# Gated delta rule on one core: transposed attention factors from transposed decays on VectorE, in place of TensorE transposes

### What does this kernel compute?

```python
def gated_delta_chunked(q, k, v, g, beta):
    ...
    g = jnp.cumsum(g.reshape(b, h, nc, CHUNK), axis=-1)
    diff = g[..., :, None] - g[..., None, :]
    decay = jnp.where(lower, jnp.exp(jnp.where(lower, diff, 0.0)), 0.0)
    a_mat = jnp.where(strict, jnp.einsum("bhncd,bhnsd->bhncs", k_beta, k) * decay, 0.0)
    t_mat = lax.linalg.triangular_solve(eye + a_mat, ...)
    ...
    qk = jnp.where(lower, jnp.einsum("bhncd,bhnsd->bhncs", q, k) * decay, 0.0)

    def step(state, inp):
        q_c, k_c, u_c, w_c, qk_c, dec_c = inp
        v_new = u_c - jnp.einsum("bhcd,bhdv->bhcv", w_c, state)
        o_c = (jnp.einsum("bhcd,bhdv->bhcv", q_c, state)
               + jnp.einsum("bhcs,bhsv->bhcv", qk_c, v_new))
        state = state * dec_c[..., None, None] + jnp.einsum("bhcd,bhcv->bhdv", k_c, v_new)
        return state, o_c
```

### What does the change do?

Three things change, all in `delta_scan`.

1. The product of queries and keys is computed with its operands exchanged, so that it comes out transposed (the product of keys with keys is symmetric and is not altered by this). The decays are computed a second time, transposed, straight into `qkT`: 20 more `scalar_tensor_tensor` of 104x104 on VectorE per head (the pieces `gapT`, with `reverse0` and the other direction's mask), then 4 exponentials of 104x520 on ScalarE (`expT`). The multiplication by the decays works in `qkT` in place of `dd`.
2. The pieces `T` are gone: 20 TensorE transposes and 5 ScalarE copies of 104x416 per head. The new pieces get places of their own (`gapT` 4 to 8, `expT` 8 to 10); no other place changes.
3. For head 0 alone, the squares of every second unit go to the PSUM banks `U_B` and `DS_B`, which no recurrence uses yet, and a unit's products wait for the copies of the unit two before, not one before.

```diff
-        TU = 2 * NCH // 4
-        t_mats = lambda u: [(m // NCH, m % NCH) for m in range(4 * u, 4 * u + 4)]
...
+        def powers_bank(h, i, d):
+
+            return (U_B, DS_B)[d] if h == 0 and i % 2 else NT_B[d]
...
@@ TensorE: prepare
-                        last = t.matmul(bank[:R, bank_of(h, x, g), j * R:(j + 1) * R], src[:, tk(c)], kT[:, s, tk(c)], start=True, stop=True)
+                        last = t.matmul(bank[:R, bank_of(h, x, g), j * R:(j + 1) * R], kT[:, s, tk(c)], src[:, tk(c)], start=True, stop=True)
                     pa.step(last, x, g)
-                for u in range(TU):
-                    yield a_place["T", u] if h else PLACES
-                    if u:
-                        aa.wait(t, h, "T", u - 1)
-                    else:
-                        va.wait(t, h, *FILLS[-1], 1)
-                    for j, (d, c) in enumerate(t_mats(u)):
-                        last = t.transpose(bank[:R, A_B, j * R:(j + 1) * R], dd[:, d, c, :], ident[:R, :R])
-                    pa.step(last, "T", u)
@@ TensorE: invert
+                    behind = i - (1 if h else 2)
+                    to, to_x = (powers_bank(h, i, d) for d in dirs)
                     if i == 0:
                         ab.wait(t, h, "n", 2)
                         vx.wait(t, h, "pc", 1)
-                    else:
-                        ab.wait(t, h, "NT", *powers[i - 1])
-                        ax.wait(t, h, "NT", *powers[i - 1])
+                    elif behind >= 0:
+                        ab.wait(t, h, "NT", *powers[behind])
+                        ax.wait(t, h, "NT", *powers[behind])
@@ TensorE: recur, before the first step
-                        aa.wait(t, h, "T", TU - 1)
+                        va.wait(t, h, *FILLS[-1], 1)
@@ VectorE: prepare
+                for d, x in pairs:
+                    for z in halves:
+                        yield a_place["gapT", d, x, z]
+                        if (d, x, z) == (*pairs[0], 0) and h >= 3:
+                            pr.wait_turn(v, h - 2)
+                        for c in few[x, z]:
+                            last = v.scalar_tensor_tensor(qkT[:, h % 3, d, c, :], gcr[:, d, tk(c)], sc[:, h % 4, d, GCT, c:c + 1], dmask[:, 1 - d, :],
+                                                          ALU.subtract, ALU.max, reverse0=True)
+                        va.step(last, "gapT", d, x, z)
...
-                        to = nt0[:R, s, d, cs(g), 0:R] if x == "kk" else dd[:, d, cs(g), :]
-                        ga.wait(v, h, "strict", d, half_of[g])
+                        if x == "kk":
+                            to = nt0[:R, s, d, cs(g), 0:R]
+                            ga.wait(v, h, "strict", d, half_of[g])
+                        else:
+                            to = qkT[:, h % 3, d, cs(g), :]
+                            aa.wait(v, h, "expT", d, half_of[g])
@@ ScalarE: prepare
+                    elif x == "expT":
+                        va.wait(a_, h, "gapT", *w, 1)
+                        some = qkT[:, s, w[0], hs(w[1]), :]
+                        aa.step(a_.activation(some, some, ACT.Exp, scale=-1.0), "expT", *w)
...
-                for u in range(TU):
-                    yield copy_place["T", u] if h else PLACES
-                    pa.wait(a_, h, "T", u)
-                    aa.step(a_.activation(qkT[:, s, :, :, :].rearrange("r d c t -> r (d c) t")[:, 4 * u:4 * u + 4, :],
-                                          bank[:R, A_B, 0:4 * R].rearrange("p (c w) -> p c w", w=R), ACT.Copy), "T", u)
```

More of the change, by code:

```diff
@@ L2779, in delta_scan @@
         FILLS = [("kk", 0), ("qk", 0), ("kk", 1), ("qk", 1), ("kk", 2), ("qk", 2)]
-        a_place = {('v', 0): 2, ('v', 1): 3, ('v', 2): 2, ('k', 0): 4, ('k', 1): 6, ('k', 2): 7, ('kk', 0): 11, ('qk', 0): 12, ('kk', 1): 13, ('qk', 1): 14, ('kk', 2): 15, ('qk', 2): 17, ('T', 0): 18, ('T', 1): 16, ('T', 2): 21, ('T', 3): 24, ('T', 4): 27, ('gap', 0, 0, 0): 1, ('gap', 0, 0, 1): 0, ('gap', 1, 0, 0): 0, ('gap', 1, 0, 1): 0, ('gap', 0, 1, 0): 1, ('gap', 0, 1, 1): 3, ('gap', 1, 1, 0): 1, ('gap', 1, 1, 1): 0}
+        a_place = {('v', 0): 2, ('v', 1): 3, ('v', 2): 2, ('k', 0): 4, ('k', 1): 6, ('k', 2): 7, ('kk', 0): 11, ('qk', 0): 12, ('kk', 1): 13, ('qk', 1): 14, ('kk', 2): 15, ('qk', 2): 17, ('gap', 0, 0, 0): 1, ('gap', 0, 0, 1): 0, ('gap', 1, 0, 0): 0, ('gap', 1, 0, 1): 0, ('gap', 0, 1, 0): 1, ('gap', 0, 1, 1): 3, ('gap', 1, 1, 0): 1, ('gap', 1, 1, 1): 0, ('gapT', 0, 0, 0): 4, ('gapT', 0, 0, 1): 4, ('gapT', 1, 0, 0): 5, ('gapT', 1, 0, 1): 5, ('gapT', 0, 1, 0): 6, ('gapT', 0, 1, 1): 7, ('gapT', 1, 1, 0): 8, ('gapT', 1, 1, 1): 8}
         d_place = {('y', 0): 8, ('y', 1): 9, ('y', 2): 10}
-        copy_place = {('exp', 0, 0): 3, ('v', 0): 2, ('exp', 1, 0): 0, ('v', 1): 3, ('exp', 0, 1): 1, ('v', 2): 0, ('exp', 1, 1): 0, ('k', 0): 4, ('k', 1): 6, ('k', 2): 7, ('T', 0): 16, ('T', 1): 18, ('T', 2): 23, ('T', 3): 26, ('T', 4): 27}
+        copy_place = {('exp', 0, 0): 3, ('v', 0): 2, ('exp', 1, 0): 0, ('v', 1): 3, ('exp', 0, 1): 1, ('v', 2): 0, ('exp', 1, 1): 0, ('k', 0): 4, ('k', 1): 6, ('k', 2): 7, ('expT', 0, 0): 8, ('expT', 1, 0): 9, ('expT', 0, 1): 9, ('expT', 1, 1): 10}
         fill_place = {('kk', 0): 11, ('qk', 0): 12, ('kk', 1): 13, ('qk', 1): 14, ('kk', 2): 15, ('qk', 2): 17}
@@ L2791, in delta_scan @@
         sum_place = {('P', 1, 0): 4, ('P', 1, 1): 1, ('P', 1, 2): 8, ('P', 2, 0): 7, ('P', 2, 1): 9, ('P', 2, 2): 11, ('P', 3, 0): 13, ('P', 3, 1): 14, ('P', 3, 2): 16, ('P', 4, 0): 13, ('P', 4, 1): 19, ('P', 4, 2): 20, ('P', 5, 0): 22, ('P', 5, 1): 17, ('P', 5, 2): 23, ('ym', 0): 24, ('ym', 1): 27, ('w', 0): 23, ('w', 1): 17, ('n', 0): 0, ('n', 1): 1, 'ms': 2, ('y', 0): 8, ('y', 1): 10, ('y', 2): 3}
-        pa = Plan(st.sem("pe_prepared"), [(x, g) for x in "vk" for g in range(NG)] + FILLS + [("T", u) for u in range(TU)])
+        pa = Plan(st.sem("pe_prepared"), [(x, g) for x in "vk" for g in range(NG)] + FILLS)
         half_of = (0, 1, 1)
@@ L2795, in delta_scan @@
         few = {(x, z): range(5 * x + 3 * z, 5 * x + 3 + 2 * z) for x in halves for z in halves}
-        va = Plan(st.sem("dve_prepared"), [("gap", *w, z) for w in pairs for z in halves]
+        va = Plan(st.sem("dve_prepared"), [(x, *w, z) for x in ("gap", "gapT") for w in pairs for z in halves]
                   + [(x, g, d) for x, g in FILLS for d in dirs])
         act_prepared = [("exp", 0, 0), ("v", 0), ("exp", 1, 0), ("v", 1), ("exp", 0, 1), ("v", 2), ("exp", 1, 1), ("k", 0), ("k", 1), ("k", 2)]
-        aa = Plan(st.sem("act_prepared"), act_prepared
-                  + [("T", u) for u in range(TU)])
+        act_prepared += [("expT", *w) for w in pairs]
+        aa = Plan(st.sem("act_prepared"), act_prepared)
         ga = Plan(st.sem("pool_prepared"), [(n, *w) for w in pairs for n in ("nbeta", "strict")])
@@ L2899, in load_decays @@
                 if h:
-                    va.wait(sp, h - 1, "gap", *pairs[-1], 1)
+                    va.wait(sp, h - 1, "gapT", *pairs[-1], 1)
                 if h >= 4:
@@ L2970, in bank_free @@
                         aa.wait_turn(t, h)
+                        va.wait_turn(t, h)
                     elif TASKS[i] in FILLS:
@@ L3063, in invert @@
                         vx.wait(t, h, "pc", 1)
-                    else:
-                        ab.wait(t, h, "NT", *powers[i - 1])
-                        ax.wait(t, h, "NT", *powers[i - 1])
+                    elif behind >= 0:
+                        ab.wait(t, h, "NT", *powers[behind])
+                        ax.wait(t, h, "NT", *powers[behind])
                     for j, c in enumerate(unit(u)):
                         if r < ROUNDS:
-                            straight(NT_B[0], 2 * j, lambda p: nt(r - 1, 0, c, p), lambda p: n(r - 1, 0, c, p))
-                            crossed(NT_B[1], 2 * j, lambda p: nt(r - 1, 1, c, p), lambda p: n(r - 1, 1, c, p))
+                            straight(to, 2 * j, lambda p: nt(r - 1, 0, c, p), lambda p: n(r - 1, 0, c, p))
+                            crossed(to_x, 2 * j, lambda p: nt(r - 1, 1, c, p), lambda p: n(r - 1, 1, c, p))
                         at = 2 * j + 1 if r < ROUNDS else j
-                        last = straight(NT_B[0], at, lambda p: n(r - 1, 0, c, p), lambda p: nt(r - 1, 0, c, p))
-                        last_x = crossed(NT_B[1], at, lambda p: n(r - 1, 1, c, p), lambda p: nt(r - 1, 1, c, p))
+                        last = straight(to, at, lambda p: n(r - 1, 0, c, p), lambda p: nt(r - 1, 0, c, p))
+                        last_x = crossed(to_x, at, lambda p: n(r - 1, 1, c, p), lambda p: nt(r - 1, 1, c, p))
                     pb.step(last, "NT", r, u)
@@ L3156, in finish @@
                             aa.wait_turn(t, H)
+                            va.wait_turn(t, H)
                             vd.wait_turn(t, h)
@@ L3333, in invert @@
                     ab.step(a_.activation(to, src, ACT.Copy), "n", f)
-                for r, u in powers:
+                for i, (r, u) in enumerate(powers):
```

(5 more changed lines are left out.)

### Where does the old version spend its time?

The page is one execution under the profiler, slowest core; times in us unless marked ns, Lnnn a source line. Parts: engine busy times, 40 slices in busy tenths (PEclk is TensorE's granted clock), DMA queues, the critical chain, the costliest instruction groups (busy, mean ns, idle before and its releaser), DMA issues. The chain is left out here.

```text
span 3577.2 us, 81528 instructions
## 1 busy us (share of the span) xinstructions
PE 3128.1 (87%) x33692; PEld 2558.0 (72%) x33692; DVE 1632.4 (46%) x2951; ACT 955.1 (27%) x1936; POOL 613.6 (17%) x695
## 2 busy tenths in 40 slices
PE   7999989899879969999999688899869967877883
PEld 6877777777658759999999577788769754444441
DVE  3146566444446543221898456666444552111114
ACT  2122221222242121111445344444331111211112
POOL 1000000111110010000232444545310001222222
PEclk9999999999989979999999799999989978999997
DMA  4334656322165243322545301210044349999997
GB/s 124 97 126 145 206 184 213 104 85 85 56 234 186 88 113 111 103 87 90 183 168 178 131 20 52 63 56 27 21 162 140 92 136 393 420 420 417 414 416 293
DMA packets 314876, 593.54 MB, mean 166 GB/s; under 512 B 57633, under 2 KB 222218, under 8 KB 285590
## 3 DMA queue, kind: packets, MB, share of 16 engines
q1 hardware_dynamic: 263348, 453.58, 35.8%
q10 hardware_dynamic: 40329, 118.90, 9.4%
q0 software_dynamic: 10928, 17.08, 1.3%
HBM read 470.26 MB, written 139.97 MB: 171 GB/s over the span
## 5 line engine op out<-in xcount | busy, mean ns | idle before, releaser
L3761 PE MATMUL ex_bank_ps<-ex_w_gate_up_sb,ex_xT_sb 128*64 128x256 f32 x2240 | 284.2, 409 | 83.3 <-DMA ex_w_gate_up_sb<-in_w_up_e 79.7
L3761 PEld LDWEIGHTS ex_bank_ps<-ex_w_gate_up_sb,ex_xT_sb 128*64 128x64 f32 x2240 | 166.4, 142 | 213.2 <-issue 132.2
L269 DVE CAST in_w_hi_sb<-in_w_sb 128x1024 fp32r<-128x1024 f32 x105 | 72.3, 688 | 439.0 <-PE in2n_bank_ps L281 217.0
L281 PE MATMUL in2n_bank_ps<-in_h_hi_sb,in_w_hi_sb 128*128 128x352 f32 (+3 forms) x696 | 229.2, 329 | 2.1 <-DVE in_h_lo_sb L486 2.1
L281 PE MATMUL in2n_bank_ps<-in_h_lo_sb,in_w_hi_sb 128*128 128x352 f32 (+3 forms) x696 | 224.4, 322 | 0.0
L281 PE MATMUL in2n_bank_ps<-in_h_hi_sb,in_w_lo_sb 128*128 128x352 f32 (+3 forms) x696 | 224.2, 322 | 0.0
L3929 DVE TENSOR_TENSOR ex_hidden_sb<-ex_silu_g_sb,ex_bank_ps 128x128 f32<-128x128 f32 x70 | 20.2, 288 | 440.3 <-ACT ex_silu_g_sb L3812 440.3
L1823 PE MATMUL mix_bank_ps<-mix_y_hi_sb,mix_wb_hi_sb 128*128 128x512 f32 (+2 forms) x480 | 171.3, 357 | 39.4 <-DVE mix_y_lo_sb L2101 29.0
L281 PE MATMUL qkv_tile_bank_ps<-in_h_hi_sb,in_w_hi_sb 128*128 128x352 f32 (+1 forms) x576 | 186.6, 324 | 7.8 <-DVE qkv_ones_r_sb L2287 7.8
L1408 POOL TENSOR_TENSOR scan_nt_and_one_sb<-scan_powers_sb,scan_masks_sb 128x128 f32<-128x128 f32 x80 | 36.8, 459 | 908.6 <-DVE scan_powers_sb L1275 908.6
L281 PE MATMUL qkv_tile_bank_ps<-in_h_lo_sb,in_w_hi_sb 128*128 128x352 f32 (+1 forms) x576 | 186.0, 323 | 0.0
(11 more groups left out here) (516 smaller groups left out, 8071.0 us busy)
## 6 DMA issues: line engine op xcount, KB each, us to landing
ex_w_gate_up_sb<-in_w_gate_e SPq DMA_DIRECT2D x70, 1024.0 KB, 20.4
ex_w_gate_up_sb<-in_w_up_e SPq DMA_DIRECT2D x70, 1024.0 KB, 29.8
ex_w_down_sb<-in_w_down_e SPq DMA_DIRECT2D x70, 1024.0 KB, 29.4
in_w_sb<-in_w_in SPq DMA_DIRECT2D x118, 512.0 KB, 4.3
scr_pT<-in_o_sb ACTq DMA_DIRECT2D x65, 512.0 KB, 3.1
scr_p2T<-in_o_sb ACTq DMA_DIRECT2D x52, 520.0 KB, 3.0
qkv_x_sb<-scr_p2T SPq DMA_DIRECT2D x8, 1560.0 KB
mix_gate_sb<-scr_pT SPq DMA_DIRECT2D x24, 512.0 KB, 3.4
```

Source lines behind the costliest of these rows:

```text
L269: dve.tensor_copy(self.w_hi[:, s, :, 0:width], w).then_inc(self.w_hi_rdy, 1)
L281: last = pe.matmul(self.psum(s, n)[:width, 0:m], w_[:, s, k, 0:width], h_[:, k, a:a + m], start=(k == 0 and z == 0), stop=(k == KT - 1 and ...
L3761: last = t.matmul(bank[m * BT:(m + 1) * BT, GU_B + b % 2, 0:2 * P], xT[:, s, k, at:at + BT], wgu[:, ws, :, k, m::M], start=(k == 0), stop= ...
```

### How fast was the old version?

| | before |
|---|---|
| time, median of 3 runs | 3579.84 us (3579.55 to 3584.18) |
| time of the profiled execution | 3578.98 us |
| its span | 3577.2 us |
| mean granted TensorE clock | 0.947 |
| TensorE matmuls, busy | 3128.1 us (87%) |
| VectorE, busy | 1632.4 us (46%) |
| ScalarE, busy | 955.1 us (27%) |
| GpSimd, busy | 613.6 us (17%) |

### Did it help?

Change in run time: +0.51%.

| | before | after |
|---|---|---|
| time, median | 3579.84 us (5 runs, 3571.92 to 3584.18) | 3598.88 us (5 runs, 3589.80 to 3601.33) |
| ratio of the times | | 1.0051, 95% interval 1.0035 to 1.0067 |
| span of the profiled execution | 3577.2 us | 3588.0 us |
| matmuls on TensorE, busy | 3128.1 us | 3122.0 us |
| VectorE, busy | 1632.4 us | 1694.4 us |

The kernel became slower by half a per cent, where 22.5 us less were forecast. The profiled execution of after is the fastest of its five, so its span shows 10.8 us of the 19. Both kernels were therefore traced once more on one chip; the second pair of spans is 3578.1 and 3592.7 us.

A forecast was written before the change was run, and what follows sets the result against it. The prediction took TensorE to set the pace in the steady part of the delta rule's stage. Its terms, 6.5 + 17 + 3 - 4 = 22.5 us faster, gave 3557 us, range 3545 to 3571.

The forecast's parts named there:

- TensorE sets the pace: Steady part of the delta rule's stage: TensorE busy for 62.2 of 70 us from 2180 to 2250 us, clock 1.00.
- 17 us for seven heads: Heads 1 to 7: of the remaining 25 us of removed transposes and idle time, 17 us were taken as gained.
- the 6.5 us in head 0's lead-in: Lead-in of head 0: nothing else keeps TensorE busy during the five groups of transposes, so about 6.5 us gained in full.
- The 3 us for the second pair of banks in head 0: Head 0: squares run under copies, where TensorE is busy for 25.2 of 34 us; 3 us gained.
- the charge of 4 us for VectorE: Whole stage: 160 more VectorE operations, 49.1 us busy, mostly find room; some precede a recurrence step, costing 4 us in all.
- The opposite case: Recurrence: all 49 us of new VectorE operations delay it, against 35 us saved; about 3594 us, chance of slower 0.04.

### Why was the prediction wrong?

**The main cause.** The 20 new VectorE operations per head, which compute the transposed decays, have two inputs in SBUF, and the first five of them were issued beside a run of four GpSimd operations that read SBUF. There nearly each lasted until a GpSimd operation ended: 4.6 to 5.3 us for five (3.9 to 5.3 in a second trace), in place of 1.26 us. The update of the recurrence's state `S` stands behind them on VectorE, and TensorE waited for it 4.2 us in each of the five full windows of the pipeline, from the first step of head 1 to the first step of head 6, 21.2 us in all (19.0 in the second trace). With as many operations of one SBUF input in their places, the five windows took 336.2 us; with the operations of the change 360.5 us in one trace and 366.1 in the other; the kernel before has 346.5 and 345.6. Whatever else the change does, it is these 24 to 30 us that turn a gain into a loss. Against the kernel with the new operations left out in those windows (342.2 us) they are 18 to 24 us; that trace has as much idle time of TensorE as the one with one input (37.6 and 37.2 us), but more time at the lower clock (13.7 us and none).

The Trainium skill states this rule in "SBUF — State Buffer", section "Who interferes with whom": a VectorE instruction with two SBUF inputs contends with a GpSimd instruction that reads SBUF. The trace agrees for the multiplications of 104x520: in head 5, beside each of them a VectorE operation that takes 0.32 us undisturbed lasted 1.1 to 1.4 us.

**What the wait costs twice.** When TensorE comes out of the wait, the granted clock is 0.71 and 0.86 in the next two stretches of 4 us. By the trace's clock records TensorE was at 1.2 GHz, the lower of its two levels, for 23.9 us of the five windows after (30.7 in the second trace) and for 6.8 us before (10.2). At half speed, 17 us more are some 8.5 us of TensorE's work, by this estimate. The comparison with one SBUF input bears it out: of the 24.3 us between that trace and the first one after, 13.9 are idle time of TensorE and 10.3 are busy time for as many matmuls. Step 1 to 2 of the recurrence, in which the wait of 4.2 us lies, grew by 5.7. The Trainium skill says in "TensorE: Matmul & The Clock Gate", Part 1, that idling throttles the clock and activity releases it; the trace agrees, with 3.83 us of idle time ahead of the 0.71.

**That TensorE sets the pace, and that taking 23.2 us of transposes and 8.5 us of waits from it gains 23.5 us, held in part.** In the steady part the forecast was 17 us for seven heads, 2.4 each. With VectorE operations that are not held, the five windows were 10.3 us shorter than before, 2.1 us per head. With the new operations left out altogether they were only 4.3 us shorter. These are single traces, two traces of one kernel differ by up to 5.6 us here, and most of the 6.0 us between these two is the clock. So neither shows 2.4 us per head, and the size of this gain is not settled.

**That the 6.5 us in head 0's lead-in are gained in full was wrong, as far as one trace shows.** With the transposes gone and the old PSUM banks for the squares, the lead-in, from the start of the stage to head 0's first step, took 94.5 us, as before (93.4 and 94.3). The trace shows the same holding, the other way round: the 20 new operations follow the 20 old ones without a gap, and GpSimd's first multiplication ends only 0.92 us after that run. GpSimd before and then after:

```profile
2013.33 3.63 POOL L3403 TENSOR_TENSOR dlt_nt_sb<-dlt_dd_sb,dlt_sc_sb 104x520 f32<-104x520 f32 x1 [6.80 <-ACT dlt_dd_sb L3314]
```

```profile
2016.90 8.39 POOL L3413 TENSOR_TENSOR dlt_nt_sb<-dlt_dd_sb,dlt_sc_sb 104x520 f32<-104x520 f32 x1 [6.52 <-ACT dlt_dd_sb L3324]
```

It takes 8.39 us in place of 3.63 (1.06 when undisturbed), and VectorE's last multiplication of the preparation ends 30.9 us after the start of the stage in place of 26.4. That is 4.5 of the 6.5 us; later in the lead-in, 15 of the new operations of head 1 take 7.80 us in one run, where 15 undisturbed ones take about 3.8, by three times the 1.26 us of five. No run took the holding out of the lead-in, so this part is read from the trace and not shown by an experiment.

**The 3 us for the second pair of banks in head 0 can't be faulted:** with the old banks the lead-in was 94.5 us in one trace, against 90.0 in the mean of four with the new ones. But those four spread from 87.8 to 92.3 us, and the one trace had more time at the lower clock, so the size is not shown.

**The step that failed is the charge of 4 us for VectorE, on the ground that it has room where the new pieces are issued.** It took each new operation at the length of the old ones and left out what GpSimd does beside it. The row quoted for the room (VectorE busy for 2.35 of 4 us, from 2256 to 2260 us) is of a stretch behind the one in which the first group would run, and only VectorE's column was read in it. The two stretches in question of the kernel before say something else in the column of GpSimd, the fifth of the busy times:

```profile
2244.00:2248.00 4.00, 3.21 (x85) 2.65 (x77) 3.14 (x12) 3.48 (x9) 3.92 (x2) 1.00 0.25 76
2248.00:2252.00 4.00, 3.97 (x89) 3.53 (x87) 1.65 (x6) 2.43 (x7) 3.84 (x5) 1.00 0.77 201
```

GpSimd is busy for 3.92 and 3.84 of 4 us. In place of 4 us for the whole stage, the new wait for `S` alone was 21.2 us of five windows, and those windows took 24 to 30 us more than with operations that nothing holds; the 160 new operations were busy for 63.0 us in place of 49.1. And the kernel before already held the same operation at times: its decays took 380 ns in the mean, where the median is 321 and the longest 1435 ns; at 2101.04 us of its trace seven of them take 5.26 us beside GpSimd's run of four.

**The load itself** is the smaller part. With 100 unheld operations of one SBUF input in the five windows, TensorE still waited 6.0 us for `rh`, an operand that VectorE makes in each step, and 3.4 us for `S`, against 1.7 and nothing before, so 7.7 us in place of the 4 allowed for the whole stage. With the decays moved to later steps, away from the GpSimd run, the kernel was still 1.0034 times the kernel before (1.0021 to 1.0046); TensorE then waited 18.1 us for `S` and `rh`, part of it again holding, since one group of five per head met other GpSimd operations and took 2.7 us.

**The opposite case**, that all 49 us of the new operations delay the recurrence and the time is 3594 us, was named with the right engine and the wrong mechanism: the operations did stand ahead of what the recurrence waits for, but their own length was not the price; five of the twenty made most of it. They were taken to come in groups of two or three, while the tables of places put two such groups at one place three times per head, five operations in a row. That 3594 us lies near the measured 3598.88 is chance.

**What stays open.** Between the forecast gain of 22.5 us and the measured loss of 19.0 lie 41.5. By the pairs of traces, 24 to 30 of them are the holding in the five windows, 4 to 5 the lead-in (9.5 forecast with the banks, 5.6 and 4.5 gained), and 4.4 to 7.9 are outside the stage. The stage accounts for 2.9 and 10.2 us of the differences of 10.8 and 14.6 us between the two pairs of traces. The rest, 7.9 and 4.4 us, lies in stages whose code is the same. Some 4 us of it are no scatter of executions: behind the last step of head 7, the rest of the program took 963.6 and 962.5 us before and 967.7 and 966.0 after. There TensorE waits once for VectorE's `mix_wb_lo`, 2.7 and 2.5 us after and 0.4 and 0.5 before, and is at a granted clock of 0.62 in the next 4 us of the first trace. The longer wait is there in every traced kernel that has the new two-input operations, and also with them left out in heads 3 to 7, but not with one input; what sets it off isn't shown. What lies ahead of the stage, 2001.8 and 2004.0 us before and 2005.6 and 2004.9 after, is within the 2002.1 to 2009.0 us of the other traces. Executions of the kernel before alone spread from 3571.8 to 3601.8 us on one chip. The five windows differ by 5.6 us between the two traces of the kernel after; idle time of TensorE for which the traces show no cause is 3.5 us in one and 7.7 us in the other.

Adding the decays to the kernel before, transposes kept, cost 40.2 us in the five windows: 21.7 us of a new wait for `S`, 13.9 us of longer matmuls at the lower clock, and the rest smaller idle times. Why the clock was low for 41.0 us there and for 23.9 and 30.7 us in the kernel after isn't shown.

### What carries over to other kernels?

Before moving work to VectorE, read GpSimd's column as well as VectorE's in the very stretch where the new operations will be issued, and count how many of their tensors come from SBUF: with two, each can last as long as the GpSimd operation beside it, as five of them did here (4.60 us in place of 1.26). Look in the trace of the kernel before for the same operation with a mean well above its median (380 and 321 ns here); it shows this before anything is changed. And price a wait on a busy TensorE at more than its length, since the matmuls behind it may run at the lower clock, as they did here (0.71 and 0.86 of it behind 3.83 us of idle time).

### What did the runs show of the hardware?

- The holding goes both ways and is uneven. Beside a run of GpSimd operations, VectorE got one operation, sometimes two, in per GpSimd operation and GpSimd was hardly longer (in the window of head 2 at most 1.42 us in place of 1.28). Beside VectorE's unbroken run of 40 operations, one GpSimd multiplication of 1.06 us took 8.39 us and got in only as the run ended.
- Not every GpSimd operation holds. The power of 104x10, whose inputs are in SBUF, shown with 1.98 us at 2168.08 us of the kernel after, had seven of the two-input operations beside it, from 2168.45 us on, that took 1.74 us together, 0.25 us each.
- A two-input operation with one input in PSUM (the state update, which also reads a scalar per row from SBUF) was not held: with one-input operations in the place of the decays, two of them took 0.59 us at 2245.47 us, beside the GpSimd multiplication that began at 2245.46, and in the kernel after 16 that began beside a GpSimd operation of 104x520 or more took at most 0.35 us each.
- The exchange of operands in the product of queries and keys cost nothing: both products of that line, 100 matmuls each in the five windows, kept their mean of 263 ns.
